# The final output kept in a buffer of its own shape instead of inside the FFN's wider input buffer

**Profile.** One profiled execution on the slowest core, in us unless ns is written; L12 is line 12 of the kernel. 1 busy time (PEld: TensorE's weight loads), 2 busy tenths in 40 slices (PEclk: granted clock), 3 DMA queues, 4 the chain that ended last, 5 costly groups with the idle time before them and its releaser, 6 DMA issues.

```text
span 487.6 us, 7130 instructions; the slowest of 8 cores (475.0 to 487.7 us)
## 1 busy us (share of the span) xinstructions
PE 451.0 (92%) x2884; PEld 402.1 (82%) x2884; DVE 196.4 (40%) x307; ACT 141.6 (29%) x269; POOL 128.6 (26%) x230
## 2 busy tenths in 40 slices
PE   0679999999999999999999999989999999999990
PEld 0147777789889899788778899979999999999990
DVE  2525567783533631763478764520022220000001
ACT  2544455510000032432887641130000000011111
POOL 1200000096554820104121100205433455430000
PEclk9989999997989999999999999988888888888997
DMA  7999845236643578914000000799999999753004
GB/s 215 335 343 309 283 159 170 89 112 250 188 141 93 167 246 247 259 28 172 2 1 0 1 2 1 247 318 337 342 317 324 344 328 258 206 174 89 0 1 49
DMA packets 27631, 87.18 MB, mean 179 GB/s; under 512 B 3152, under 2 KB 5072, under 8 KB 27600
## 3 DMA queue, kind: packets, MB, share of 16 engines
q1 hardware_dynamic: 27600, 86.74, 56.7%
HBM read 85.35 MB, written 1.38 MB: 178 GB/s over the span
## 4 chain that ended last, share of the span: by engine, by line
PE 86%; DMA 4%; ACT 4%; SPq 2%; DVE 2%; issue 1%; DVEq 0%; ACTq 0%
PE psum L1952 22%; PE psum L1710 14%; PE psum L1577 14%; PE psum L1643 6%; PE psum L1585 5%; PE psum L1874 4%; PE psum L1905 3%; DMA ada_over_h<-in_ada 3%; PE psum L1647 2%; PE psum L1930 2%; PE psum L1620 2%; PE psum L1690 2%; PE psum L1848 1%; PE psum L1801 1%; PE psum L1853 1%; PE psum L1917 1%
## 5 line engine op out<-in xcount | busy, mean ns | idle before, releaser
L1952 PE MATMUL psum<-h,raw_weights_c 128*128 128x147 f32 (+1 forms) x512 | 76.8, 321 | 1.8 <-ACT h L1201 1.8
L1952 PEld LDWEIGHTS psum<-h,raw_weights_c 128*128 128x128 f32 x512 | 76.4, 218 | 2.0 <-issue 2.0
L1710 PE MATMUL psum<-weights_a,h_hi 128*128 128x288 f32 (+1 forms) x256 | 69.4, 361 | 1.0 <-DVE weights_a L1237 1.0
L1710 PEld LDWEIGHTS psum<-weights_a,h_hi 128*128 128x128 f32 x256 | 46.4, 199 | 6.6 <-DVE weights_a L1237 1.2
L1710 PE MATMUL psum<-weights_a,h_lo 128*128 128x288 f32 (+1 forms) x128 | 45.4, 355 | 0.0
L1551 DVE TENSOR_TENSOR u<-psum,conv_sums 128x441 f32<-128x441 f32 (+1 forms) x8 | 4.6, 580 | 94.3 <-ACT conv_sums L1214 94.3
L878 POOL TENSOR_TENSOR rope_cos_part<-rope_inputs,rope_slots 128x128 f32<-128x128 f32 (+1 forms) x32 | 14.1, 462 | 98.3 <-ACT rope_inputs L1100 77.6
L1254 DVE SCALAR_TENSOR_TENSOR ada_sums<-ada_raw,silu_c,ada_sums 128x512 f32<-128x512 f32 x42 | 33.6, 841 | 12.9 <-DMA ada_raw<-in_ada 12.8
L1643 PE MATMUL psum<-h_hi,weights_a 128*128 128x512 f32 x128 | 36.8, 410 | 0.4 <-ACT h_hi L1070 0.4
L1577 PE MATMUL psum<-u,raw_weights_c 128*128 128x147 f32 x268 | 36.0, 298 | 0.0
L1577 PEld LDWEIGHTS psum<-u,raw_weights_c 128*128 128x128 f32 x268 | 35.7, 198 | 0.0
(11 more groups left out here) (251 smaller groups left out, 815.4 us busy)
## 6 DMA issues: line engine op xcount, KB each, us to landing
raw_weights_c<-in_w SPq DMA_DIRECT2D x47, 512.0 KB, 11.8
raw_weights_a<-in_w SPq DMA_DIRECT2D x26, 512.0 KB, 7.2
ada_raw<-in_ada SPq DMA_DIRECT2D x26, 512.0 KB, 3.9
raw_weights_b<-in_w SPq DMA_DIRECT2D x17, 512.0 KB, 6.3
x_slots<-in_x SPq DMA_DIRECT2D x4, 1024.0 KB, 11.7
ada_over_h<-in_ada SPq DMA_DIRECT2D x8, 512.0 KB, 16.8
ada_late<-in_ada SPq DMA_DIRECT2D x8, 512.0 KB, 10.2
ada_over_weights<-in_ada SPq DMA_DIRECT2D x6, 512.0 KB, 18.2
```

The lines of the kernel that those rows point to most:

```text
L1710: ins = pe.matmul(dst, x[:, k, cols], weights(part, k), start=(k == 0 and j == 0), stop=(k == KT - 1 and j == 2))
L1952: ins = pe.matmul(out[:, Q * j + at:Q * j + Q], w[:, P * k:P * k + P], hn[:, k, at:], start=(k == 0), stop=(k == KT - 1))
```

**Old kernel.**

- time, median of 3 runs: 494.01 us (491.81 to 494.11)
- the profiled execution's own time: 489.69 us
- span of its slowest core (core 5): 487.7 us
- spans of the 8 cores: 475.0 to 487.7 us
- busy on core 5: PE, DVE, ACT, POOL: 451.0, 196.4, 141.6, 128.6 us
- moved by DMA on core 5: 87.18 MB, 85.35 MB of it read from HBM

**Reference program.**

```python
def rmsnorm(x, g):
    xf = x.astype(jnp.float32)
    y = xf * lax.rsqrt(jnp.mean(xf * xf, axis=-1, keepdims=True) + EPS)
    return (y * g.astype(jnp.float32)).astype(x.dtype)
...
    x = x + g1 * mix                                            # three mixers, one output projection
    h = rmsnorm(x, p["g_norm2"][l]) * (1.0 + sc2) + sh2
    f, buf = _conv_ffn(h, prev, l, p)                           # w_up, causal conv, silu, gate, w_down
    x = x + g2 * f
...
y = rmsnorm(x, p["g_final"])
```

**Patch.**

`y_out` gets a tensor of its own, `[8, 147]`, allocated in a scope that closes at once, so that `hn` begins at the same place: no space is added, and the two overlap as before (`hn` is dead when `y_out` is written). Each operation, its engine, its order and its shape stay; only the distance between blocks of `y_out` goes from 149 to 147 values, so that three blocks of a lane are 441 values in one run of 1764 bytes, where they were three runs of 588 bytes.

```diff
         rb_c = s4("residual_rstd", [Q])
+        y_scope = ExitStack()
+        y_out = sbuf(y_scope)("y", [KT, OWN])
+        y_scope.close()
         hn = s4("h2", [KT, Q])
...
         ada_acc_late = s4("ada_sums_late", [1024])
-        y_out = hn[:, :, 0:OWN]
```

**After the run.** The edit saved 0.88% of the run time.

| | before | after |
|---|---|---|
| time, median of 8 runs each | 494.06 us | 489.85 us |
| ratio after to before | | 0.9912 (95% interval 0.9896 to 0.9928) |
| slowest of the three landings, by core | 3.8 to 7.4 us | 2.0 to 3.1 us |
| last wait of the SyncE queue, slowest core | 6.9 us | 1.8 us |

A landing is the time from the issue of a store until its semaphore reports it done. In the execution profiled before, cores 4 to 7 had a lower granted clock than cores 0 to 3 (0.936 against 0.954) and took 1.6% longer, a slow state that the ratio leaves out; so spans are not compared here, only the stretch behind the last product.

The account below looks back on a forecast made before the run. The prediction took the program's end to be bound by a chain of products, three stores and the wait for the last landing. Taking 1.3 us, about half of at most 2.6 us, off 494.01 gave 492.7 us, range 490.2 to 494.7 us.

Parts of the forecast that it names:

- The stores end the program, and no arithmetic changes: Program's end: products, three stores, last wait form a chain; stores alone fill the final 8 to 9 us; operations keep their times.
- 1024 packets become 384: Output stores: the 1024 output packets of 588 bytes, of 1072 in all, should become 384 of 1764 or 1176 bytes.
- The most that packets can be worth is 2.6 us: Final stores: core 5 needs about 5.2 us, core 2 about 2.6 us; the difference is the most expected.
- the term of 1.3 us: Final stores: fewer, longer writes give back about half of 2.6 us, taken as 1.3 us off 494.01 us.
- small writes in contention: Core 5's slow stores: if this is the slow part, fewer and longer writes give back about half of 2.6 us.
- shared bandwidth: Core 5's slow stores: if this is the slow part, fewer and longer writes give back nearly nothing; no separate chance given.
- At 300 GB/s small packets are not the limit: Core 2's stores: same small packets move at about 300 GB/s, so larger ones give a few tenths at most.
- The other side: Final stores: 16 engines share less evenly, stores take 1.5 us more, 495.5 us; slower by over 0.5% had chance 0.06.

**Why the prediction was right in direction and wrong in size.**

Forecast were 492.7 us, between 490.2 and 494.7 us; measured were 489.85 us, 4.3 us less than before by the ratio. A gain of over 0.5%, which came, had been given a chance of 0.25.

The main cause of the gain: the output of a core was written to DRAM as 1024 pieces of 588 bytes, most of whose ends lie off the multiples of 64 bytes, and such pieces were confirmed late: the slowest store of each core landed, that is, had its semaphore report it done, 3.8 to 7.4 us after its issue. The change joins three of them into one, so that 2 x 1024 ends become 2 x 384, and the slowest landing falls to 2.0 to 3.1 us. The wait for the stores is the last thing that the program does; on the slowest core of each profile it went from 6.9 to 1.8 us. That it is the ends and not the number of packets was shown by two kernels that store 512 bytes of each block: with pieces at multiples of 512 bytes, 1024 packets landed in 2.1 to 2.2 us and the ratio was 0.9921 (0.9891 to 0.9951); with pieces of the same size that begin every 588 bytes, the slowest landings were 3.8 to 5.7 us and the ratio 0.9968 (0.9938 to 0.9999). The ratios' intervals overlap; the landings of no two cores do. Pieces of 576 bytes, as many as before and like them without gaps, landed in 2.3 to 2.7 us with their ends on multiples of 64 bytes.

Step by step:

- *The stores end the program, and no arithmetic changes.* Right. VectorE's two products took 0.62 and 1.12 us before and 0.62 and 1.17 us after, GpSimd's 1.14 and 1.19 us. The operations' denser operands bring nothing that shows: with whole rows stored from the old, wider buffer the landings fell nearly as far (2.1 to 3.3 us), and with the new buffer and gaps left in DRAM they did not fall (4.4 to 6.9 us, ratio 0.9991).
- *1024 packets become 384.* Right: 1072 packets in all before, 432 after.
- *The most that packets can be worth is 2.6 us, the difference in moving time between core 5, which slowed to 70 to 100 GB/s, and core 2, which moved the same packets at 300 GB/s; about half of it, 1.3 us, comes back.* This step failed, and it carried the sum: the term of 1.3 us measured 4.3 us. The reading of the two cores was near (from the first to the last slice with bytes 5.5 and 2.8 us, so 2.7 us apart), but that half of it would come back had no row behind it, and to take it for the bound made two errors. First, core 2 was taken as free of the cost. It was not: its stores landed within 3.7 to 4.5 us, as the lines behind this list show, and after the change within 2.0 to 2.2 us. Second, the moving of bytes was taken for the whole of the store. On core 2 the last bytes had passed the engines at about 472.3 us, but the last store, issued at 470.2 us, landed some 4.5 us later, near 474.7 us: about 2.4 us in which the DMA rows show nothing and the semaphore is still out. After the change that tail is 0.6 us (last slice with bytes ends at 487.4 us; issue at 485.8 us plus 2.2 us is 488.0 us). On the slowest cores the moving went, to within a slice of the DMA rows, from 5.5 to 2.25 us, and the tail from about 2.5 to 0.6 us (before, bytes end by 484.75 us and the landing is at 479.9 + 7.4 = 487.3 us): 3.2 + 1.9 = 5.1 us, all of the shorter wait. Over the eight cores the slowest landing fell from 6.2 us on average to 2.35 us, 3.8 us. The measured 4.3 us lies between the two figures. The tail follows the ends of the pieces and not their number: with 512 bytes of each block on multiples of 512, the tail on the slowest core was 0.3 us (bytes end by 463.9 us, landing at 462.1 + 2.1 = 464.2 us), and with as many pieces of 512 bytes every 588 bytes 2.3 us (461.75 us, and 458.3 + 5.7 = 464.0 us). The forecast laid the slow part to small writes in contention or to shared bandwidth. In this pair of kernels number and size are equal and the ends alone differ. Joining pieces takes away packets and cut ends together, so the direction came out right without the cause that the runs show.
- *At 300 GB/s small packets are not the limit, so that a quiet core gains only tenths.* The first half held: 1024 packets of 512 bytes on the boundaries moved near 300 GB/s and cost nothing that shows, landing at 2.1 us. The conclusion did not follow: core 2 moved its bytes at about 300 GB/s before the change and still landed 2.3 us later (4.5 against 2.2 us) than after it.
- *The other side: fewer packets share the 16 engines less evenly, and stores take 1.5 us longer.* It did not happen; after the change the rate within a store was 320 to 380 GB/s on the slowest core, against about 300 GB/s before, and no store on any core took more than 3.1 us to land.

The stores of core 2 before the change, which the forecast took as free of the cost:

```profile
L862 SPq DMA_DIRECT2D out_y<-h x3: 378/400/487, 468.7 to 470.2; - x3
...
DMA to landing us min/median/max: 3.7/4.2/4.5
```

A landing is the better row because of what it includes. The Trainium skill, page "DMA: Bandwidth & Descriptors", section "Anatomy of one DMA — SWDGE (gpsimd) path", puts most of a transfer's fixed time in the receipt: the semaphore goes up only when the last byte is confirmed in the target memory. These stores come from the SyncE queue; they agree in that they land behind their last byte, but not in one fixed size: the tail was about 2.4 to 2.5 us before and 0.6 us, of a landing of 2.2 us, after. The Trainium skill, page "DMA: Bandwidth & Descriptors", section "Specifications", sets 512 bytes as the smallest transfer at line rate, and below it a read-modify-write. Here the pieces of 588 bytes, above that size, landed at up to 7.4 us with most of their ends off multiples of 64 bytes, and those of 512 bytes at 2.1 us or at up to 5.7 us by where they began: size alone did not decide the landing, and the measurement goes ahead of the page.

What stays open: what the memory does with a cut unit was not seen, only when it was done, and the unit may be of 64 bytes or less. Nor is the cost proportional to the number of cut ends. Averaged over the cores, the slowest landing was 2.1 us with none (512-byte pieces on their multiples), 2.4 us with at most 768 in long runs (after the change), 3.6 us with 1024 (588-byte pieces every 1024 bytes, with gaps between them) and 6.2 us with at most 2048 (before). Why the cores of one run differ, as 3.8 us on core 3 and 7.4 us on core 5 before the change, is not shown: each core's times count from its own start, so they do not tell which cores wrote together, and no run separated the cores.

**What to carry to other kernels.**

When a program ends in stores, read the landing of each and the last wait of the queue, not the rate at which bytes move alone: here about 2.4 us of a store came after its last byte. Lay the output out so that a lane's part is one run, and where the shape allows let pieces begin and end on multiples of 64 bytes or more: 1024 pieces of 512 bytes on their boundary landed in 2.1 to 2.2 us on every core, where 384 long pieces off it needed up to 3.1 to 3.3 us. A core taken as the undisturbed floor has to be checked for the cost in question before a difference to it is called an upper bound.

**What the runs showed that the prediction had not expected.**

- Where a piece begins and ends in DRAM moved its landing by up to 3.5 us at the same number, size and source of packets (2.1 to 2.2 us against 3.8 to 5.7 us for the slowest landing of a core).
- Pieces of 588 bytes that begin on a multiple of 1024 bytes and only end off a boundary still landed in 3.1 to 4.2 us.
- With both ends cut the engines' rate fell from 300 to 70 to 100 GB/s on core 5 of the kernel before, while core 2 kept about 300 GB/s and still landed in 4.5 us; with 512-byte pieces on their multiples it stayed near 300 GB/s within each store. That a delay at the memory reaches back to the moving of bytes would fit this, but was not shown.
- The issue of a store of joined runs took 0.33 to 0.43 us against 0.38 to 0.49 us.
